# Values and keys split into rotating slots, the local set first, and turned tiles first in each step

**Trace summary.** One profiled execution on the slowest core, in us unless ns is written; L12 is line 12 of the kernel. 1 busy time (PEld: TensorE's weight loads), 2 busy tenths in 40 slices (PEclk: granted clock), 3 DMA queues, 4 the chain that ended last, 5 costly groups with the idle time before them and its releaser, 6 DMA issues. The chain is left out here.

```text
span 1849.4 us, 32331 instructions
## 1 busy us (share of the span) xinstructions
PE 1731.7 (94%) x10749; PEld 1539.9 (83%) x10749; DVE 1088.6 (59%) x2482; ACT 958.0 (52%) x1644; POOL 872.5 (47%) x508
## 2 busy tenths in 40 slices
PE   7999999999889999999999967888897999999998
PEld 5787877899878898889889846778796989899897
DVE  5746456422298888888888877777443433424151
ACT  5434343432257887878878867888323312222130
POOL 1515243300138878778778747665231333333231
PEclk9999999999899999999999988999899999999999
DMA  7284666644699999999999876320535565665752
GB/s 229 92 290 172 231 235 213 189 138 118 200 311 353 330 344 358 337 342 337 341 349 344 299 229 163 81 69 1 174 130 204 205 250 228 271 250 227 272 214 110
DMA packets 190955, 426.72 MB, mean 231 GB/s; under 512 B 24201, under 2 KB 85514, under 8 KB 189394
## 3 DMA queue, kind: packets, MB, share of 16 engines
q1 hardware_dynamic: 185330, 414.24, 64.5%
q10 hardware_dynamic: 2304, 8.39, 1.7%
q0 software_dynamic: 3168, 2.11, 0.5%
HBM read 392.36 MB, written 119.59 MB: 277 GB/s over the span
## 5 line engine op out<-in xcount | busy, mean ns | idle before, releaser
L1060 POOL TENSOR_TENSOR vv_lo<-v_raw,vv_hi 128x1024 fp32r<-128x1024 f32 x178 | 400.5, 2257 | 147.2 <-ACT vv_hi L1143 140.9
L1903 POOL TENSOR_TENSOR w_lo<-w_raw,w_hi 128x2048 fp32r<-128x2048 f32 x39 | 180.7, 4635 | 337.8 <-ACT w_hi L1918 337.8
L1135 ACT ACTIVATE kt_hi<-ktp 128x1024 fp32r<-128x1024 f32 (+1 forms) x192 | 186.1, 969 | 106.5 <-PE ktp L1322 105.5
L1162 DVE TENSOR_TENSOR kt_lo<-ktp,kt_hi 128x1024 fp32r<-128x1024 f32 (+1 forms) x192 | 221.0, 1151 | 5.5 <-ACT kt_hi L1135 3.7
L1336 PE MATMUL s_ps<-kt_hi,q_st 128*128 128x256 f32 (+3 forms) x768 | 205.1, 301 | 4.5 <-DVE mx_parts L1215 4.2
L1322 PE MATMUL ktp<-ident,k_raw 128*128 128x128 f32 x1440 | 192.5, 276 | 10.9 <-DVEq L1150 6.2
L1322 PEld LDWEIGHTS ktp<-ident,k_raw 128*128 128x128 f32 x1440 | 168.4, 142 | 37.1 <-issue 8.1
L696 PE MATMUL acc<-w_hi,xn_hi 128*128 128x512 f32 x480 | 195.0, 406 | 2.4 <-POOL w_lo L335 2.4
L1143 ACT ACTIVATE vv_hi<-v_raw 128x1024 fp32r<-128x1024 f32 (+1 forms) x192 | 191.3, 997 | 6.6 <-PE o_ps L1352 5.2
L696 PE MATMUL acc<-w_lo,xn_hi 128*128 128x512 f32 x480 | 190.6, 397 | 0.0
L1336 PE MATMUL s_ps<-kt_lo,q_st 128*128 128x256 f32 (+3 forms) x768 | 190.2, 281 | 0.0
(11 more groups left out here) (243 smaller groups left out, 4182.3 us busy)
## 6 DMA issues: line engine op xcount, KB each, us to landing
k_raw<-in_cache_fox_k SPq DMA_DIRECT2D x256, 256.0 KB, 6.1
v_raw<-in_cache_fox_v SPq DMA_DIRECT2D x256, 256.0 KB, 5.3
out_win_kv_sample<-in_cache_win_kv SPq DMA_DIRECT2D x32, 2040.0 KB, 9.5
w_raw<-in_w_in SPq DMA_DIRECT2D x32, 1024.0 KB, 5.9
k_raw<-in_cache_win_kv SPq DMA_DIRECT2D x40, 512.0 KB, 10.0
v_raw<-in_cache_win_kv SPq DMA_DIRECT2D x40, 512.0 KB, 10.6
w_raw<-in_w_up SPq DMA_DIRECT2D x16, 1024.0 KB, 5.3
w_raw<-in_w_down SPq DMA_DIRECT2D x16, 1024.0 KB, 5.1
```

The costliest lines, as they stand in the source:

```text
L1060: gp.tensor_tensor(vv_lo[:, slot, 0:tiles, :], v_raw[:, i % RAW_RING, 0:tiles, :], vv_hi[:, slot, 0:tiles, :].bitcast(F32), ALU.subtract). ...
L1135: act.activation(kt_hi[:, slot, :, 0:n], ktp[:, i % 2, :, 0:n], ACT.Copy).then_inc(k_hi, 1)
L1162: ve.tensor_tensor(kt_lo[:, slot, :, 0:n], ktp[:, i % 2, :, 0:n], kt_hi[:, slot, :, 0:n].bitcast(F32), ALU.subtract).then_inc(k_lo, 1)
L1903: gp.tensor_tensor(w_lo[:, slot, :], w_raw[:, slot, :], w_hi[:, slot, :].bitcast(F32), ALU.subtract).then_inc(slab_lo_done, 1)
```

**Old kernel.**

| what | before |
|---|---|
| median of three runs | 1852.18 us (1850.48 to 1853.21) |
| the profiled execution: own time, span | 1851.22 us, 1849.4 us |
| mean granted clock of TensorE | 0.978 |
| PE, DVE, ACT, GpSimd busy, whole span | 94%, 59%, 52%, 47% |
| HBM read, written | 392.36 MB, 119.59 MB |

**Task.**

```python
def fox_prompt(q, k, v, logf):
    ...
        s = jnp.einsum('bqhd,bkhd->bhqk', qb, k).astype(jnp.float32) * scale
        s = s + cb[..., :, None] - c[..., None, :]
        qpos = start + jnp.arange(Q_BLOCK)
        p, _ = softmax_stats(s, kpos[None, :] <= qpos[:, None])
        return jnp.einsum('bhqk,bkhd->bqhd', p.astype(v.dtype), v)
...
DIL_PATTERNS = ((128, 1), (512, 4), (2048, 16))
        for g, ((w, r), (q, k, v)) in enumerate(zip(DIL_PATTERNS, dil)):
            o, lse = dilated_prompt(q, k, v, w, r)
...
def merge_groups(outs, lses):
    o = jnp.stack(outs, 0)
    a = jax.nn.softmax(jnp.stack(lses, 0), axis=0)
    return jnp.einsum('gbsh,gbshd->bshd', a.astype(o.dtype), o)
```

**Patch.** High and low parts of the keys get five slots instead of four and those of the values six, used in turn. The values are split at steps 27, 28, 35 and 36 of a pair instead of 35 to 38, the first head's queries at 7 instead of 0, the keys at 12 instead of 13. The value products take the local set first, then sets 0, 2, 3; at the last key tile they take 2, 1, 3, 0. The product that begins on two regions of the accumulator is cut in two. ACT does turned tiles before exponentials, DVE low parts before masks. The raw values move into the second slot of the weight slabs, so that slab 1 of the next stage is loaded at the end of this one.

```diff
@@ -1366,9 +1366,20 @@
 TURN_BEHIND, LOW_BEHIND, WEIGH_BEHIND = 24, 25, 26
 WEIGH_STEP = 4
 COPY_BEHIND = WEIGH_BEHIND + 3 * WEIGH_STEP + 1
-Q_AT, K_AT = (0, 18), 13
-V_HI_BEHIND, V_LO_BEHIND = 35, 36
+Q_AT, K_AT = (7, 18), 12
+K_RING, V_RING = 5, 6
+V_AT = (27, 28, 35, 36)
+WEIGH_ORDER = (2, 0, 1, 3)
+LAST_ORDER = (1, 2, 3, 0)
+
+
+def weighed_as(kt, w):
+
+    return LAST_ORDER[w] if kt == 3 else WEIGH_ORDER[w]
+
+
 BANKS = 3
+FIRST_WIN = min(w for w, x in enumerate(WEIGH_ORDER) if x)
 
 
 def chunk(i):
@@ -1412,15 +1423,15 @@
         causal = sb("causal", [P, P])
         masks = sb("masks", [P, 2 * P + 2 * SEQ])
         q_raw, k_raw = (qk_raw[:, n].rearrange("p (s n) -> p s n", s=SETS) for n in range(2))
-        v_raw = sb("v_raw3", [P, SETS, Q_TILES, P])
+        v_raw = w_raw[:, 1].rearrange("p (s t n) -> p s t n", s=SETS, t=Q_TILES)
         bias = sb("bias", [P, 2, SEQ])
         bias_diag = sb("bias_diag", [P, 2, SEQ])
         q_hi = sb("q_hi", [P, 2, SETS, SEQ], F32R)
         q_lo = sb("q_lo", [P, 2, SETS, SEQ], F32R)
-        k_hi = sb("k_hi3", [P, SETS, SEQ], F32R)
-        k_lo = sb("k_lo3", [P, SETS, SEQ], F32R)
-        v_hi = sb("v_hi3", [P, SETS, Q_TILES, P], F32R)
-        v_lo = sb("v_lo3", [P, SETS, Q_TILES, P], F32R)
+        k_hi = sb("k_hi3", [P, K_RING, SEQ], F32R)
+        k_lo = sb("k_lo3", [P, K_RING, SEQ], F32R)
+        v_hi = sb("v_hi3", [P, V_RING, Q_TILES, P], F32R)
+        v_lo = sb("v_lo3", [P, V_RING, Q_TILES, P], F32R)
         probs = sb("probs3", [P, s_cols])
         mx_parts = sb("mx_parts3", [P, 2, 3])
         neg_mx, den, r_den = (sb(n, [P, 2, Q_TILES]) for n in ("neg_mx3", "den3", "r_den3"))
@@ -1491,6 +1502,18 @@
 
             return SETS * p + j + 1
 
+        def k_slot(p, j):
+
+            return (SETS * p + j) % K_RING
+
+        def v_slot(p, w):
+
+            return (SETS * p + w) % V_RING
+
+        def value_set(w):
+
+            return SET_ORDER[WEIGH_ORDER[w]]
+
         @block.sync
         def _(sp):
             def load_values(p):
@@ -1506,8 +1529,7 @@
             sp.dma_start(masks[:], a["c_masks"]).then_inc(in_small, 16)
             load_bias(0, 1)
             load_values(0)
-            for n in range(2):
-                load_branch_slab(sp, a, w_raw, slab_loaded, n)
+            load_branch_slab(sp, a, w_raw, slab_loaded, 0)
             for p in range(PAIRS):
                 more = p + 1 < PAIRS
                 if more:
@@ -1537,6 +1559,8 @@
                     sp.wait_ge(v_split, pieces(p, SETS - 1))
                     hold(sp)
                     load_values(p + 1)
+            sp.wait_ge(v_split, pieces(PAIRS - 1, SETS - 1))
+            load_branch_slab(sp, a, w_raw, slab_loaded, 1)
 
         @block.gpsimd
         def _(gp):
@@ -1551,13 +1575,16 @@
                 if 0 <= j < SETS and not first:
                     s = SET_ORDER[j]
                     gp.wait_ge(k_split_hi, pieces(p, j))
-                    gp.tensor_tensor(k_lo[:, s], k_raw[:, s], k_hi[:, s].bitcast(F32), ALU.subtract).then_inc(k_split, 1)
-
-            def values_lo(p, i):
-                if i < SETS:
-                    s = SET_ORDER[i]
-                    gp.wait_ge(v_split_hi, pieces(p, i))
-                    gp.tensor_tensor(v_lo[:, s], v_raw[:, s], v_hi[:, s].bitcast(F32), ALU.subtract).then_inc(v_split, 1)
+                    slot = k_slot(p, j)
+                    gp.tensor_tensor(k_lo[:, slot], k_raw[:, s], k_hi[:, slot].bitcast(F32), ALU.subtract).then_inc(k_split, 1)
+
+            def values_lo(w):
+                def stage(p, i):
+                    if i == 0:
+                        gp.wait_ge(v_split_hi, pieces(p, w))
+                        slot, s = v_slot(p, w), value_set(w)
+                        gp.tensor_tensor(v_lo[:, slot], v_raw[:, s], v_hi[:, slot].bitcast(F32), ALU.subtract).then_inc(v_split, 1)
+                return V_AT[w] + 1, stage
 
             def normalise(p, i):
                 if i % 4 != 3:
@@ -1586,7 +1613,7 @@
             for x in (q_hi, q_lo):
                 gp.memset(x[0:64, 1].bitcast(F32), 0.0).then_inc(zeroed, 1)
             gp.tensor_copy(o_all[:, :, SEQ:N_TOK], o_t[:].rearrange("p k q n -> p (k q) n"))
-            straight(PAIRS, CHUNKS, (0, diagonals), (RECIP_BEHIND, normalise), (1, split_lo), (V_LO_BEHIND, values_lo))
+            straight(PAIRS, CHUNKS, (0, diagonals), (RECIP_BEHIND, normalise), (1, split_lo), *(values_lo(w) for w in range(SETS)))
 
         @block.scalar
         def _(act):
@@ -1601,7 +1628,7 @@
                     act.wait_ge(q_in[0], 16)
                     act.activation(q_hi[0:64, 0, s], q_raw[0:64, s], ACT.Copy).then_inc(first_hi, 1)
                     act.wait_ge(k_in, 16)
-                    act.activation(k_hi[:, s], k_raw[:, s], ACT.Copy).then_inc(first_hi, 1)
+                    act.activation(k_hi[:, k_slot(0, i)], k_raw[:, s], ACT.Copy).then_inc(first_hi, 1)
                 for hh in range(2):
                     j = i - Q_AT[hh]
                     if 0 <= j < SETS and not (first and hh == 0):
@@ -1613,14 +1640,18 @@
                 if 0 <= j < SETS and not first:
                     s = SET_ORDER[j]
                     act.wait_ge(k_in, 16 * (p + 1))
-                    done(act, scored, at_chunk(p, 28 + j) - CHUNKS)
-                    act.activation(k_hi[:, s], k_raw[:, s], ACT.Copy).then_inc(k_split_hi, 1)
-            def values_hi(p, i):
-                if i < SETS:
-                    s = SET_ORDER[i]
-                    act.wait_ge(v_in, 16 * SETS * (p + 1))
-                    done(act, weighed, at_chunk(p, i) - SETS)
-                    act.activation(v_hi[:, s], v_raw[:, s], ACT.Copy).then_inc(v_split_hi, 1)
+                    done(act, scored, at_chunk(p - 1, 28 + j - 1) if j else at_chunk(p - 2, 28 + SETS - 1))
+                    act.activation(k_hi[:, k_slot(p, j)], k_raw[:, s], ACT.Copy).then_inc(k_split_hi, 1)
+
+            def values_hi(w):
+                def stage(p, i):
+                    if i == 0:
+                        act.wait_ge(v_in, 16 * SETS * (p + 1))
+                        old = SETS * p + w - V_RING
+                        if old >= 0:
+                            done(act, weighed, at_chunk(old // SETS, 28 + LAST_ORDER.index(WEIGH_ORDER[old % SETS])))
+                        act.activation(v_hi[:, v_slot(p, w)], v_raw[:, value_set(w)], ACT.Copy).then_inc(v_split_hi, 1)
+                return V_AT[w], stage
 
             def exponentials(p, i):
                 if not unit_ends(i):
@@ -1639,20 +1670,22 @@
             def turns_hi(p, i):
                 hh, qt, s = chunk(i)
                 n = len(tiles_of(i)) * P
-                done(act, weighed, at_chunk(p, i) - CHUNKS // 2)
+                done(act, weighed, at_chunk(p, i - i % 4 + (LAST_ORDER if i % 16 >= 12 else WEIGH_ORDER).index(i % 4)) - CHUNKS // 2)
                 done(act, turned, at_chunk(p, i))
                 act.activation(turned_part(pt_hi, i), t_ps[:, i % BANKS, 0:n].rearrange("p (k n) -> p k n", n=P), ACT.Copy).then_inc(turned_hi, 1)
 
             def outputs(p, i):
+                at = at_chunk(p, i)
+                i += LAST_ORDER[i % 4] - i % 4
                 hh, qt, s = chunk(i)
                 if qt < Q_TILES - 1 or not unit_ends(i):
                     return
                 kind, rows = chunk_kind(i), slice(64 * hh, 64 * hh + 64)
-                done(act, weighed, at_chunk(p, i))
+                done(act, weighed, at)
                 dst = o_all[rows, bass.ds(p + kind * PAIRS, 1), 0:SEQ].rearrange("p a n -> p (a n)")
                 act.activation(dst, o_ps[rows, kind, :], ACT.Copy).then_inc(o_copied, 1)
 
-            straight(PAIRS, CHUNKS, (EXP_P_BEHIND, exponentials), (NORM_BEHIND, normalise), (TURN_BEHIND, turns_hi), (COPY_BEHIND, outputs), (0, split_inputs), (V_HI_BEHIND, values_hi))
+            straight(PAIRS, CHUNKS, (TURN_BEHIND, turns_hi), (EXP_P_BEHIND, exponentials), (NORM_BEHIND, normalise), (COPY_BEHIND, outputs), (0, split_inputs), *(values_hi(w) for w in range(SETS)))
 
         @block.vector
         def _(ve):
@@ -1662,7 +1695,7 @@
                 ve.wait_ge(first_hi, 2 * j + 1)
                 ve.tensor_tensor(q_lo[0:64, 0, s], q_raw[0:64, s], q_hi[0:64, 0, s].bitcast(F32), ALU.subtract).then_inc(first_lo, 1)
                 ve.wait_ge(first_hi, 2 * j + 2)
-                ve.tensor_tensor(k_lo[:, s], k_raw[:, s], k_hi[:, s].bitcast(F32), ALU.subtract).then_inc(first_lo, 1)
+                ve.tensor_tensor(k_lo[:, k_slot(0, j)], k_raw[:, s], k_hi[:, k_slot(0, j)].bitcast(F32), ALU.subtract).then_inc(first_lo, 1)
             ve.wait_ge(in_small, N_SMALL)
 
             def queries_lo(p, i):
@@ -1717,8 +1750,8 @@
                 ve.tensor_tensor(turned_part(pt_lo, i), t_ps[:, i % BANKS, 0:n].rearrange("p (k n) -> p k n", n=P),
                                  turned_part(pt_hi, i).bitcast(F32), ALU.subtract).then_inc(turned_lo, 1)
 
```

(24 more changed lines are left out.)

**After the run.** Change in run time: +1.3%.

The changed kernel took 1875.81 us (1873.04 to 1876.04, four runs) against 1851.33 us for the kernel before (four runs): ratio 1.0132, 95% interval 1.0111 to 1.0154. It is 24.5 us slower. The profiled execution took 1873.04 us, its span is 1871.3 us and its mean granted clock 0.971, where it was 0.978.

What follows compares the result with a forecast made beforehand. PE was taken to set the pace in the prompt attention, busy 164 of 195 us. Idle -5, clock -2.5, extra matmuls +3.4 and waits +2 gave about -2 us: 1850 us, range 1840 to 1860.

Steps and rivals of the forecast that it cites:

- together about +2 us: Prompt attention, second heads and boundaries: net cost of PE's waits made by the new value product order, about +2 us.
- extra matmuls: Prompt attention: one 512-wide product becomes two 256-wide, 0.14 us, three times in each of eight heads, 3.4 us.
- The way to slower that the forecast named: Eight waits on the same step's tile each 1.5 us longer, clock falling too: +12 us, 1864 us; slower 0.33.
- 3.6 us at a pair's second head and 2 to 2.5 us at a boundary: Before a head's first product: PE stalls; at second heads, 5 us of ACT and DVE against 1.4 us of PE.
- about 3 us of idle: At a pair's second head: idle said to stand there already, set against the new 3.6 us stall.
- 2.5 us were to come back through the clock: Prompt attention, granted clock averaging 0.94: 2.5 us gained through the clock.
- 2 us of gain from it and from the boundaries after the first: Prompt attention: 2 us of idle back at the other boundaries and elsewhere from the new order in ACT and DVE.
- -5 us of idle and -2.5 us of clock: Prompt attention: idle gain of 3 us at the first boundary and 2 us elsewhere, plus 2.5 us through the clock.
- the start of the chain at a pair's second head: ACT's copy of chunk 28 waits until the last forgetting product ends, ahead of other work; stall of 3.6 us.

**Why the prediction was wrong.**

The main cause of the slowdown is the new order of the value products. With that order alone put back the changed kernel took 1840.3 us instead of 1875.8, 9.7 us less than the kernel before beside it. In the new order the first value product of each head needs a tile that was turned in its own step. Before these products PE stood for 28.2 us; with the order put back, 7.4 us stand before all value products.

**The forecast.** It was 1850 us, no change, within 1840 to 1860. Measured were 1875.8 us. The step that failed is the term "together about +2 us" for the waits that the product order makes. With its extra matmuls, for which the sum had 3.4 us, that order costs 35.5 us, or 31.9 us where the order inside a step is the old one. The way to slower that the forecast named is what came: eight waits longer than counted and a lower clock. It was priced at 12 us, 1864 us.

**The mechanism was seen.** The prediction said that a head's first product would need a tile turned in its own step, and that PE would stand for 3.6 us at a pair's second head and 2 to 2.5 us at a boundary, the first head of a pair. The trace shows 4.5 us at the second heads of the first three pairs and 1.97 us at the last; at the boundaries it shows 1.83 us and then three times 3.6 to 3.7 us. So the stalls were counted 1 us or so too short. At the first pair's second head 0.5 us of this is a query split on DVE: ACT had the tile's high part ready at 1158.19 us, and DVE was busy with the split until 1158.70.

**What it was weighed against was wrong.** The stall at a pair's second head was set against "about 3 us of idle" already standing there. The kernel before had 1.59 us at these places; its idle of 3.4 to 3.7 us stood at the boundaries. And that one would not have stood: with both orders put back no wait of 0.8 us or more is left before a pair's first head, and with the product order alone put back all waits before value products together are 7.4 us, against 28.2 us in the changed kernel. At the boundaries the new stalls replace idle time that the rest of the change removes. They had to be priced against the kernel with the other parts done, not against the one before.

**The clock went the other way.** 2.5 us were to come back through the clock. Instead the stage's granted clock fell from 0.92 to 0.86; with the product order put back it is 0.94. In one stall PE did nothing for 4.4 us, in which the granted clock fell from 1.00 to a mean of 0.64, and that of the next 3.8 us was 0.52, so near the lower of its two levels, 1.2 GHz; then it was 1.00 again. There a low-part product of 512 columns took 0.63 us, and 0.39 us once the clock was back. Of the 12.6 us of busy time that the product order adds, the 24 extra matmuls explain an estimated 3.4 us (0.14 us in each of 24 places, from the 280 ns and 422 ns of the kernel before). The other 9 us go with the lower clock. Where the order inside a step is the old one, the product order adds 7.2 us of busy time, so 4 us beside the extra matmuls. The Trainium skill, "TensorE: Matmul & The Clock Gate", section "What's actually happening", says of this clock that "the default state is throttled, and activity releases the throttle". By that rule a stall is paid for a second time, in part, after it has ended; the trace agrees, with 0.52 behind the stall and 1.00 after it. But the price does not follow the length of the stalls: with the first product waiting only for what it reads PE stood 17.6 us instead of 28.2, and the stage's clock was 0.86 all the same; with the order inside a step put back it stood 31.8 us, and the clock was 0.88.

**Turned tiles first was no gain.** The forecast had 2 us of gain from it and from the boundaries after the first. Alone on the kernel before it took 1859.4 us, 9.4 us more. On top of the longer rings and the moved splits it costs 8.0 us (1832.3 to 1840.3), and put back alone in the changed kernel it gives 11.6 us. Each engine works through its list in order, and the turned tile of a step comes from PE's same step, while exponentials and masks of the step were ready earlier. Put first, the tile holds them up: DVE stood 46.2 us for ACT's turned tiles instead of 14.0, ACT 45.5 us for PE's instead of 30.0, and PE 6.1 us for DVE's maxima instead of 2.9. The Trainium skill, "Trainium Architecture — The Big Picture", section "Inside one NeuronCore", states that each engine has its own instruction stream and that engines meet only through semaphores. These waits are such meetings, made earlier than the data allow.

**Moving the splits was worth more.** Key and value parts now lie in rings of five and six slots for four sets, so that splits can be spread over the steps. The prediction had -5 us of idle and -2.5 us of clock for it, with the order in a step counted in. Rings, split steps and moved raw values alone took 1832.3 us, 17.0 us less than before. Between them they took the stage from 203.8 to 188.2 us. The waits before value products fell from 17.6 to 7.5 us, with them the 6.7 us in which PE stood for the low part of the values. Which of the three parts gives how much was not tried.

**Inside the product order.** Three waits lie behind each other at a head's start: the low part of the tile from the same step, the copy of the window accumulator, and ACT's copy into a tile that the last forgetting product still reads. Letting the first product wait only for what it reads gave 11.1 us. Its stall then fell from 4.5 to 2.5 us at the second heads, where it ended with the accumulator's copy, and from 3.6 or 3.7 to 2.6 us at the boundaries from the second pair on. Putting back only the last key tile's order, which ends the third wait, gave 9.2 us: the later boundaries fell to 2.0 us, and the stalls of 4.5 us at the second heads stayed. The prediction took the third wait for the start of the chain at a pair's second head. There it made no difference; it lengthens the stalls at the later boundaries by 1.6 us. Taking one wait away uncovers the next, on the same ACT. How the 35.5 us divide among the three is not settled, since they overlap and no kernel had the first and the third taken away together.

**What to carry to other kernels.**

Ask how far the leading engine is ahead of its helpers: here, at the first pair's second head, ACT took up the tile 3.4 us after PE had turned it. A consumer that is moved forward into the step of its own tile has to wait this out: its stall was about what the helpers had queued before that tile, less what PE still had to do. In these kernels it paid to put first inside a step what is ready first, not what is wanted most: three comparisons gave 8 to 12 us. When a change has several parts, price a new wait against the kernel with the other parts done: here a gain of 17 us lay under losses of 8 and 35.5.

**What the runs showed of the hardware.**

The new product order cost PE about 9 us of slower work beside some 21 us of idle time. The stage's clock was 0.86 with eight stalls of 1.8 to 4.5 us before the value products, and 0.94 with waits of at most 0.9 us there.

The length of a stall alone did not tell what the clock did behind it. In the kernel before, three stalls of 1.59 us at the second heads were each followed by 3 us at a granted clock of 1.00 and a 512-wide first product of 0.47 us. With both orders put back, three stalls of 1.6 us stood at the same places, and the 3 us behind them had 0.50, 0.68 and 1.00; the first product behind the first of them took 0.76 us. With only the last key tile's order put back, three stalls of 2.0 us were followed by 1.00, 0.54 and 0.56. What told these cases apart is open.
